# Expert weight slots over freed chunks, router inside the projection, gates before the gather's transposes, and elementwise work moved to GpSimd

## The chip, the cores and the metric

One NeuronCore of a Trainium2 chip runs the whole program. The metric is the device time of one execution in microseconds (us), as the median of several runs. The engines are TensorE (PE, its weight loads shown as PEld), VectorE (DVE), ScalarE (ACT), GpSimd (POOL) and SyncE (SP), which here only starts transfers.

## The reference, cut to what matters

The reference is one decoder layer for 1024 prompt tokens and 32 sample tokens of width 1024: three mixers side by side, one output projection, a norm, a mixture of 32 experts, a second norm.

```python
q_a, k_a, v_a, u_b, q_c = jnp.split(x @ w_in, SPLITS, axis=-1)
# A: windowed attention, 8 heads x 64, three dilations, combined by their denominators
# B: trailing means over 2/4/8/16 positions minus the token, a map per group, a scale
# C: attention into 256 memory tokens, 4 heads x 64
mix = jnp.concatenate([attn, pool, memo], axis=-1) @ w_o
h1 = layer_norm(DN_ALPHA * x + mix, ln1_g, ln1_b)
# experts: best of 4 groups, then the best 2 of its 8 experts
gate = p_group * one_hot(group) * softmax(best two) * one_hot(best two)
y = sum over experts of (silu(h1 @ w_gate) * (h1 @ w_up) * gate) @ w_down
out = layer_norm(DN_ALPHA * h1 + y, ln2_g, ln2_b)
```

## The kernel before, in words

The program is written engine by engine. Each engine runs its own list in order; semaphores tie the lists together. A product that needs more than one pass is made of a rounded high part (cast by ScalarE) and a low remainder (a subtraction on VectorE): high x high, high x low, low x high.

**Input projection** (`proj`, L306 to L338, PE loop at L679): eight banks of results in turn, evacuated by VectorE and ScalarE alternately.

**Attention**: `units` (L397) lists 48 units: 4 pairs of window heads x 8 query blocks ("w"), then 2 pairs of memory heads x 8 ("c"). For a unit, PE forms `scores`, VectorE takes the minimum with the bias (`mins`, L1247), ScalarE the exponential (`exps`, L1040), VectorE divides by the denominator (`divided`, L1268, whose reciprocal is L1274 and whose scaling is L1276), PE transposes in `items` of up to two key blocks, ScalarE or VectorE copies these out of PSUM (L510), PE forms `values`, and ScalarE stores the heads (`o_out`). PE runs two units ahead with the scores. The work of the sample tokens and of the pooling is strewn among the units as `extra` steps (L418): pooling products from unit 5 on, the first sample scores ("ss", 0) in unit 10. Their operands are made by VectorE in `sample_queries` (L1229, called in unit 2) and `pool_differences` (L1207, units 3 and 4) from running sums that POOL makes first (L1659). The weight of the output projection is split during units 40 to 47 (`WO_SPLIT_AT`): ScalarE casts (L1093), VectorE subtracts (L1391).

**Output projection and routing** (PE loop at L898): nine chunks of 128 tokens (the last of 32). For chunk c, PE forms `mix(c, 0)`, transposes h1 of the chunk before, forms `mix(c, 1)`, then the `router` of the chunk before and the `rank` of the one before that. VectorE runs `first_norm(c)` (L1401), the remainder of the heads two chunks ahead (`cat_rest`), `chosen(c - 1)` (L1423, the two experts of each token) and `placed(c - 2)` (L1454, their places). After the last chunk it makes the gather's indices (L1486), the gate values (`gate_values`, L1496) and the remainders of the first expert's weights (`weights_rest`, L1516).

**Experts** (PE loop at L978): the tokens of expert e are gathered by POOL's indirect transfer (L1695), transposed (L939), split, multiplied with gate and up weights (4 slots of loads, `GUF`, 2 of high parts, `GUH`), activated, multiplied with the down weights (5 slots, `WD`), and scattered by POOL (L1699). SP loads weights as slots come free (L609 to L633). PE's `gates()` (L918) turns the gate values into one factor a row; it stands behind the first gather's transposes.

**Last norm** (L1012, L1179, L1628): the two expert rows of a token are added by PE, or by VectorE for chunks 0, 4 and 8; ScalarE forms mean, squares and root; VectorE finishes; SP stores.

Of the kernel before, what the change touches and what calls it, by code (L numbers as in the profile page):

```python
# [113 lines left out]
def build(nc, I, O):  # L114
    ctx = ExitStack()
    with ctx:
# [16 lines left out]
        CATH, CATL = overlay("cat_high", 8448, KT, TOK), overlay("cat_low", 18576, KT, TOK)  # L133
        GU_AT, GUH_AT = (0, 18576, 27024, 37520), (4096, 22672)
# [3 lines left out]
        XGL = [overlay(f"xg_low{s}", (34064, 13312)[s], KT, CAP) for s in range(2)]  # L138
# [62 lines left out]
        WD = [at(x, 2, D) for x in (11264, 44688, 46736, 48784, 41616)]  # L201
        XG = [at(x, D) for x in (31120, 32144, 50832, 35472, 36496)]
        SIL = [at(8192 + 256 * s, DE) for s in range(2)]
        ACTV = [at(8704 + 256 * s, DE) for s in range(2)]
        AT = [at(15872 + 256 * s, 2, P) for s in range(2)]
        YS = [at(9216 + D * s, D) for s in range(2)]
        OXGT, OSIL = at(20624, KT, P), at(8192, 2, P)

        GB2 = at(0, 2, D)
# [32 lines left out]
        s_sum, s_pool = sem("s_sum"), sem("s_pool")  # L242
# [6 lines left out]
        s_dve, s_pl = sem("s_dve"), sem("s_pl")  # L249
# [19 lines left out]
        s_zero, s_ysum, s_vsum = sem("s_zero"), sem("s_ysum"), sem("s_vsum")  # L269
# [11 lines left out]
        PE_SUM = [c for c in range(CH) if c % 4]  # L281

        def row_sum(c):

            if c % 4 == 0:
                return YP[c][:, 0, :]
            j = PE_SUM.index(c)
            return PS[:, 1024 * (j % 4):1024 * (j % 4) + 1024]

        def summed(eng, c):  # L290

            if c % 4:
                eng.wait_ge(s_ysum, PE_SUM.index(c) + 1)
            else:
                eng.wait_ge(s_vsum, c // 4 + 1)
# [94 lines left out]
        def cat_parts(c):  # L390

            return tuple(t[:, :, c * P:c * P + rows(c)] for t in (CAT, CATH, CATL))
# [54 lines left out]
        def score_at(u, s):  # L447

            return 1024 * s + (512 * (u % 2) if units[u][0] == "c" else 0)
# [39 lines left out]
        R0 = 13600 + 324  # L489
        RE = [at(17920 + CH * NE * k, CH, NE) for k in range(2)]  # L490
        RVT = [at(17184 + CH * NE * k, CH, NE) for k in range(2)]
        RVG = [at(R0 + 576 + CH * NE * k, CH, NE) for k in range(2)]
        RX = at(R0 + 1440, CH, NE)
# [30 lines left out]
        def _(sp):  # L524
# [76 lines left out]
            for c in range(CH):  # L601
# [10 lines left out]
            for c in range(CH - 2, CH):  # L612
                store_h1(c)
            load_dn(sp, 0)
            for e in (1, 2):
                for half in range(2):
                    load_gu(sp, e, half)
                load_dn(sp, e)
            sp.wait_ge(s_ht, 2 * CH)
            sp.wait_ge(s_h1d, 16 * CH)  # L620
            for half in range(2):
# [1162 lines left out]
```

## Time and profile before

| | |
|---|---|
| median of 3 runs | 992.29 us (992.18 to 996.69) |
| profiled execution: its own time | 994.26 us |
| profiled execution: span from first to last instruction | 992.4 us |
| mean granted TensorE clock | 0.953 |
| PE busy | 902.3 us (91%) |
| VectorE busy | 578.0 us (58%) |
| ScalarE busy | 387.9 us (39%) |
| POOL busy | 186.9 us (19%) |
| chain that ended last | PE 82%, VectorE 10%, ScalarE 3%, DMA 3%, issue 2% |

How to read it: the span runs through five stages in order: input projection (to about 213 us), attention (to 454), output projection (to 579), routing (to 619), experts (to 944), last norm. A busy share of the whole span is a mean over them; what a change in a stage is worth is read in that stage's windows and timeline. In a timeline row stand the start, the length, engine, line, operation, the tiles written and read, how many instructions, and in brackets how long the engine sat idle before and what released it. The clock is the share of TensorE's full speed that was granted.

### The profile page before, as it was taken

Reading aid. Unit: us, or ns where it says so; the run is one execution under the profiler, and the core shown is the slowest. Engines: PE = TensorE matmul, PEld = TensorE weight load, DVE = VectorE, ACT = ScalarE, POOL = GpSimd, SP = SyncE. Lnnn points to the kernel's source line nnn. Section 1 sums busy time; section 2 is a strip of 40 time slices with the busy share of each in tenths; the row PEclk is TensorE's granted clock in tenths of the full one; section 3 lists DMA queues with packets and bytes.
Section 4 is the critical chain, followed back from the end, with each engine's and each line's share of the span. In section 5 each row is a group of like instructions: output and inputs, shape, how many; then the busy total and the mean of one; then the engine's idle time right before and its main releaser. Section 6 shows DMA issues by size and latency. Waiting matters only on the chain.

```text
span 992.4 us, 13499 instructions
## 1 busy us (share of the span) xinstructions
PE 902.3 (91%) x5178; PEld 649.0 (65%) x5178; DVE 578.0 (58%) x1178; ACT 387.9 (39%) x739; POOL 186.9 (19%) x85
## 2 busy tenths in 40 slices
PE   6999999987899999868999985999999999999944
PEld 6999879963555545536888864666666666666521
DVE  6202020038665665684687775578787878787438
ACT  5202020024455645472111022464646464645136
POOL 0000000050000000000000003155555555555200
PEclk9999999998999999997999975999999999999967
DMA  9999999299776857507742069899999999997285
GB/s 355 305 351 362 369 344 344 90 359 265 255 290 241 298 168 245 203 24 261 254 170 85 27 233 332 304 348 366 361 353 361 348 360 371 364 371 270 84 313 221
DMA packets 54850, 273.51 MB, mean 276 GB/s; under 512 B 13985, under 2 KB 16545, under 8 KB 39681
## 3 DMA queue, kind: packets, MB, share of 16 engines
q1 hardware_dynamic: 46016, 247.97, 69.7%
q0 software_dynamic: 8768, 24.66, 7.1%
q8 instruction: 43, 0.70, 0.3%
q14 instruction: 23, 0.18, 0.1%
HBM read 256.33 MB, written 95.30 MB: 354 GB/s over the span
## 4 chain that ended last, share of the span: by engine, by line
PE 82%; DVE 10%; ACT 3%; DMA 3%; issue 2%; SPq 0%; DVEq 0%; POOLq 0%; ACTq 0%
PE psum L667 75%; PE psum L726 4%; PE psum L939 2%; DVE back L1276 1%; DMA back<-h_d,back 1%; ACT back L510 1%; DVE back L1258 1%; DMA middle<-pair_d 1%; DVE stats L1261 1%; PE psum L865 1%; ACT back L1049 1%; DVE front L1284 1%; DVE front L1286 1%; PE psum L962 1%; DVE back L510 0%
## 5 line engine op out<-in xcount | busy, mean ns | idle before, releaser
L1699 POOL DMA_INDIRECT pair_d<-front,back x32 | 134.7, 4208 | 167.7 <-DVE front L1540 167.7
L667 PE MATMUL psum<-back,front 128*64 128x128 f32 (+1 forms) x904 | 151.6, 360 | 5.3 <-ACT back L510 4.4
L667 PEld LDWEIGHTS psum<-back,front 128*64 128x64 f32 (+1 forms) x904 | 71.3, 148 | 61.0 <-issue 52.4
L667 PE MATMUL psum<-gu_high,xg_high 128*112 128x512 f32 x256 | 103.9, 406 | 0.9 <-DVE xg_low L1525 0.9
L667 PE MATMUL psum<-gu_high,xg_low 128*112 128x512 f32 x256 | 101.9, 398 | 0.0
L667 PE MATMUL psum<-x_high,w_high 128*128 128x352 f32 x288 | 93.9, 326 | 8.3 <-DVE w_low L376 8.3
L667 PE MATMUL psum<-gu_low,xg_high 128*112 128x512 f32 x256 | 101.1, 395 | 0.0
L667 PE MATMUL psum<-x_low,w_high 128*128 128x352 f32 x288 | 93.2, 324 | 0.0
L667 PE MATMUL psum<-x_high,w_low 128*128 128x352 f32 x288 | 93.1, 323 | 0.0
L667 PE MATMUL psum<-front 64*128 64x256 f32 (+5 forms) x320 | 79.8, 521 | 10.8 <-DVE stats L1258 10.5
L1540 DVE SCALAR_TENSOR_TENSOR front<-psum,back 112x512 f32<-112x512 f32 x64 | 45.1, 747 | 68.8 <-PE psum L667 68.8
L510 ACT COPY back<-psum 128x512 f32<-128x512 f32 (+1 forms) x88 | 46.9, 547 | 84.6 <-PE psum L726 84.5
L1520 DVE TENSOR_TENSOR gu_low<-back,gu_high 128x1024 fp32r<-128x1024 f32 x64 | 74.0, 1219 | 0.0
L726 PE MATMUL psum<-consts,back 128*128 128x128 f32 x352 | 60.9, 294 | 13.0 <-DVE back L1276 13.0
L1145 ACT ACTIVATE front<-psum 112x256 f32<-112x256 f32 x32 | 12.3, 385 | 152.8 <-PE psum L667 152.8
L1679 POOL MEMSET back<- 128x1024 f32 x2 | 1.8, 949 | 366.5 <-PE psum L667 366.5
L1202 DVE TENSOR_SCALAR front<-psum 128x352 f32<-128x352 f32 (+5 forms) x26 | 13.8, 533 | 98.0 <-PE psum L667 98.0
L726 PEld LDWEIGHTS psum<-consts,back 128*128 128x128 f32 x352 | 37.9, 144 | 42.1 <-issue 38.7
L667 PEld LDWEIGHTS psum<-front 64*128 64x128 f32 (+2 forms) x320 | 32.4, 190 | 47.9 <-issue 32.2
L1131 ACT CAST gu_high<-back 128x1024 fp32r<-128x1024 f32 x64 | 62.5, 1056 | 1.5 <-DMA back<-w_gu 1.4
L667 PE MATMUL psum<-wo_high,cat_high 128*128 128x512 f32 (+1 forms) x144 | 58.9, 409 | 3.1 <-DVE cat_low L1396 3.1
L667 PEld LDWEIGHTS psum<-x_high,w_high 128*128 128x128 f32 x288 | 54.7, 190 | 8.4 <-DVE w_low L376 8.3
(209 smaller groups left out, 1682.8 us busy)
## 6 DMA issues: line engine op xcount, KB each, us to landing
back<-w_gu SPq DMA_DIRECT2D x32, 1024.0 KB, 15.9
out_win_k_s<-cache_win_k SPq DMA_DIRECT2D x16, 2044.0 KB, 13.7
out_win_v_s<-cache_win_v SPq DMA_DIRECT2D x16, 2044.0 KB, 12.3
back<-w_down SPq DMA_DIRECT2D x25, 1024.0 KB, 15.1
front<-w_gu SPq DMA_DIRECT2D x16, 1024.0 KB, 13.2
middle<-w_gu SPq DMA_DIRECT2D x16, 1024.0 KB, 13.9
back<-winkT SPq DMA_DIRECT2D x8, 1792.0 KB, 7.3
back<-cache_win_v SPq DMA_DIRECT2D x8, 1024.0 KB, 7.5
```

The costliest lines, as they stand in the source:

```text
L510: return copy(PTB[n % 4].rearrange("p a b -> p (a b)")[:, 0:w], bank(4 + n % 2)[:, 0:w])
L667: return nc.tensor.matmul(out, lhsT, rhs, start=start, stop=stop, skip_group_check=True)
L726: last = nc.tensor.transpose(b[:, (2 * j + s) * P:(2 * j + s) * P + P], SP[(u % 3) * 2 + s][:, kb * P:kb * P + P], ident)
L865: last = nc.tensor.transpose(bank(4 + hf)[:, j * P:j * P + m], H1[0:m, c, k * P:k * P + P], ident[0:m, 0:m])
L939: last = nc.tensor.transpose(bank(hf)[:, j * P:j * P + CAP], XG[e % 5][0:CAP, k * P:k * P + P], ident[0:CAP, 0:CAP])
L962: last = nc.tensor.transpose(bank(6)[:, f * P:f * P + CAP], ACTV[e % 2][0:CAP, f * P:f * P + P], ident[0:CAP, 0:CAP])
L1131: nc.scalar.copy(GUH[e % 2][:, k, :], GUF[e % 4][:, k, :]).then_inc(s_wh, 1)
L1145: nc.scalar.activation(SIL[e % 2][0:CAP, :], bank(2 + e % 2)[0:CAP, 0:DE], ACT.Silu).then_inc(s_sil, 1)
L1202: proj_out(n, lambda to, src: V_.tensor_scalar(to, src, proj[n][4], None, ALU.mult)).then_inc(s_pe_d, 1)
L1520: V_.tensor_tensor(GUL[e % 4][:, k, :], GUF[e % 4][:, k, :], GUH[e % 2][:, k, :].bitcast(F32), ALU.subtract).then_inc(s_wl, 1)
L1540: V_.scalar_tensor_tensor(YS[e % 2][0:CAP, h], bank(4 + n)[0:CAP, :], GS[0:CAP, e:e + 1], XG[e % 5][0:CAP, h], ALU.mult, ALU.add).then_inc ...
L1699: G.indirect_dma_start(pair_d, bass.IndirectOffsetOnAxis(ap=IDX[0:CAP, NE + e:NE + e + 1], axis=0), YS[e % 2][0:CAP, :], None, bounds_chec ...
```

## The change

- **Memory plan.** The heads are split into blocks by chunk (`cat_parts`), the low parts in a place of their own under h1. So the heads' place is free once all nine remainders are formed, and each chunk's high part is free after its product. The slots of the expert weights (`GU_AT`, `GUH_AT`, `WD`) are laid over these. SP loads the first experts' weights during chunks 5 to 8 instead of after chunk 8.
- **PE's order.** `mix` is cut in 3 + 5 of its 8 steps; `rank(c - 2)` stands inside the first half, `router(c - 1)` inside the second. `gates()` stands ahead of the first gather's transposes.
- **VectorE's order.** `chosen(c - 1)` stands ahead of `first_norm(c)`, `placed(c - 1)` behind it; the heads' remainders run four chunks ahead; the first expert's weight remainders are formed within chunks 7 and 8 (ScalarE's casts of them before the root of chunk 8); gate values come directly behind the indices, the pair indices after them.
- **Moved to POOL.** Pooling differences (each scaled and subtracted in two instructions), sample queries, and all eight remainders of w_o.
- **Memory heads.** One minimum and one reciprocal for both heads of a unit; the exponentials wait for both minima.
- **Small things.** Dummy exponential and root on ScalarE ahead of the first real one; chunk 1 of the last norm added by VectorE.

The diff, cut to its core:

```diff
-        CATH, CATL = overlay("cat_high", 8448, KT, TOK), overlay("cat_low", 18576, KT, TOK)
-        GU_AT, GUH_AT = (0, 18576, 27024, 37520), (4096, 22672)
+        CATH, CATL = overlay("cat_high", 8448, 1, KT * TOK)[:, 0], overlay("cat_low", 35472, 1, KT * TOK)[:, 0]
+        GU_AT, GUH_AT = (8448, 18576, 37520, 27024), (22672, 4096)
...
-        WD = [at(x, 2, D) for x in (11264, 44688, 46736, 48784, 41616)]
+        WD = [at(x, 2, D) for x in (12544, 41616, 44688, 46736, 48784)]
...
-        PE_SUM = [c for c in range(CH) if c % 4]
+        OWN_SUM = (0, 1, 4, 8)
+        PE_SUM = [c for c in range(CH) if c not in OWN_SUM]
...
-            return 1024 * s + (512 * (u % 2) if units[u][0] == "c" else 0)
+            return 512 * s + 1024 * (u % 2) if units[u][0] == "c" else 1024 * s
...
                 if c >= 2:
+                    if c == CH - 1:
+                        sp.wait_ge(s_ht, 2 * 6)
+                        sp.wait_ge(s_h1d, 16 * 6)
                     store_h1(c - 2)
+                if c == 5:
+                    sp.wait_ge(s_mix, 4)
+                    for half in range(2):
+                        load_gu(sp, 0, half)
+                if c == 6:
+                    sp.wait_ge(s_lo, len(splits) + CH)
+                    for half in range(2):
+                        load_gu(sp, 1, half)
+                if c == 7:
+                    sp.wait_ge(s_mix, 6)
+                    load_dn(sp, 0)
+            for half in range(2):
+                load_gu(sp, 2, half)
+            store_h1(CH - 2)
             sp.wait_ge(s_mix, CH)
             for half in range(2):
-                load_gu(sp, 0, half)
...
+                load_gu(sp, 3, half)
+            store_h1(CH - 1)
+            load_dn(sp, 2)
+            load_dn(sp, 3)
...
+            first, second = range(0, 3), range(3, KT)
             for c in range(CH):
-                mix(c, 0)
+                mix(c, 0, first)
+                if c >= 2:
+                    rank(c - 2)
+                mix(c, 0, second)
                 if c:
                     h1_transposes(c - 1)
-                mix(c, 1)
+                mix(c, 1, first)
                 if c:
                     router(c - 1)
-                if c >= 2:
-                    rank(c - 2)
+                mix(c, 1, second)
+            rank(CH - 2)
             pe.wait_ge(s_r, CH - 1)
-            for c in range(CH - 3):
+            for c in range(CH - 2):
                 positions(c)
             h1_transposes(CH - 1)
             router(CH - 1)
-            rank(CH - 2)
-            positions(CH - 3)
+            positions(CH - 2)
             rank(CH - 1)
-            positions(CH - 2)
             positions(CH - 1)
...
-            pe.wait_ge(s_idx, 1)
+            gates()
             gather_transposes(0)
-            gates()
...
+            for c in range(CH):
+                m = rows(c)
+                if c >= 1:
+                    h1t_copy(c - 1)
+                if c == CH - 1:
+                    act.wait_ge(s_lo, len(splits) + CH)
+                    weights_rounded(0)
...
-            weights_rounded(0)
+            weights_rounded(1)
+            nc.scalar.activation(MV2[:, 0, 3:4], EPSC, ACT.Exp).then_inc(s_root, 1)
...
-                else:
-                    V_.tensor_reduce(MN[:, x:x + 1], ps[:, 0:N_MEM], AX.X, ALU.min).then_inc(s_min, 1)
+                elif s:
+                    dve.wait_ge(s_S, x + 1)
+                    both = PS[:, score_at(u, 0):score_at(u, 0) + 1024].rearrange("p (a n) -> p a n", a=2)[:, :, 0:N_MEM]
+                    V_.tensor_reduce(MN[:, x - 1:x + 1], both, AX.X, ALU.min).then_inc(s_min, 2)
...
-                if u == 2:
-                    sample_queries()
-                if u == 3:
-                    pool_differences(0)
-                if u == 4:
-                    pool_differences(1)
                 for e in extra[u]:
                     x_out(e)
-                for k in WO_SPLIT_AT.get(u, ()):
-                    full, high, low = wo_parts(k)
-                    dve.wait_ge(s_hi, len(splits) + k + 1)
-                    V_.tensor_tensor(low, full, high.bitcast(F32), ALU.subtract).then_inc(s_lo, 1)
...
             for c in range(CH):
+                if c:
+                    chosen(c - 1)
                 first_norm(c)
-                if c + 2 < CH:
-                    cat_rest(c + 2)
-                if c >= 1:
-                    chosen(c - 1)
-                if c >= 2:
-                    placed(c - 2)
+                if c + 4 < CH:
+                    cat_rest(c + 4)
+                if c:
+                    placed(c - 1)
+                if c == CH - 2:
+                    weights_rest(0, (0, 1))
+            weights_rest(0, (2, 3))
             chosen(CH - 1)
-            placed(CH - 2)
-            placed(CH - 1)
...
+            for t in range(2):
+                for g in range(2):
+                    r = slice(64 * g, 64 * g + 64)
+                    src = (PA, PBUF)[g]
+                    step(G.tensor_tensor(PA[r, t, UH:UH + 16], src[r, t, UH:UH + 16], pool_inv[r, t, 0:16], ALU.mult))
+                    step(G.tensor_tensor(PA[r, t, UH:UH + 16], PA[r, t, UH:UH + 16], UP[r, t, UH:UH + 16], ALU.subtract))
+                    step(G.tensor_scalar(PA[r, t, UH + 16:UH + SEQ], src[r, t, UH + 16:UH + SEQ], pool_inv[r, t, 16:17], None, ALU.mult))
+                    step(G.tensor_tensor(PA[r, t, UH + 16:UH + SEQ], PA[r, t, UH + 16:UH + SEQ], UP[r, t, UH + 16:UH + SEQ], ALU.subtract))
+                pool.sem_inc(s_pool, 1)
...
+            step(G.memset(at(47760, 1536), 0.0))
...
+            for k in range(KT):
+                full, high, low = wo_parts(k)
+                pool.wait_ge(s_hi, len(splits) + k + 1)
+                G.tensor_tensor(low, full, high.bitcast(F32), ALU.subtract).then_inc(s_wol, 1)
+                pool.wait_ge(s_wol, k + 1)
```

## Rows read from the trace of the kernel before

**Rows 1.** Windows: length; busy PE, PEld, DVE, ACT, POOL; clock; DMA share; GB/s.

```profile
225.00:250.00 25.00, 16.53 (x114) 8.78 (x110) 23.02 (x67) 10.10 (x23) 0.00 (x0) 0.86 0.91 249
425.00:450.00 25.00, 15.82 (x131) 10.23 (x132) 22.72 (x60) 18.66 (x51) 0.00 (x0) 0.92 0.01 1
...
579.30:619.20 39.90, 23.48 (x136) 22.18 (x135) 28.32 (x89) 12.53 (x17) 9.59 (x10) 0.54 0.98 345
```

**Rows 2.** Timeline, VectorE in units 2 to 5: queries, next minimum, a pooling product.

```profile
225.89 1.34 DVE L1231 MEMSET back<- 128x1536 f32 x1 [0.27 <-issue]
...
231.24 0.96 DVE L1258 CUSTOM_DVE_ANT_0 back<-psum,back 128x768 f32<-128x768 f32 x1
...
236.41 1.27 DVE L1215 SCALAR_TENSOR_TENSOR middle<-middle,consts,front 64x1008 f32<-64x1008 f32 x1
```

**Rows 3.** Timeline, VectorE in cross attention: copies two units apart, a pair of minima.

```profile
423.45 0.69 DVE L510 COPY back<-psum 128x512 f32<-128x512 f32 x1 [0.81 <-PE psum L726]
...
425.64 0.75 DVE L1261 TENSOR_REDUCE stats<-psum 128x1 f32<-128x256 f32 x2
...
428.34 0.69 DVE L510 COPY back<-psum 128x512 f32<-128x512 f32 x1 [1.03 <-PE psum L726]
...
434.41 0.69 DVE L510 COPY back<-psum 128x512 f32<-128x512 f32 x1
```

**Rows 4.** Timeline, POOL's running sums: a long one and the shortest.

```profile
208.16 2.36 POOL L1664 TENSOR_TENSOR middle<-middle 128x1025 f32<-128x1025 f32 x1
...
212.57 0.26 POOL L1664 TENSOR_TENSOR back<-back 128x32 f32<-128x32 f32 x1
```

**Rows 5.** Timeline, POOL beside VectorE's remainders, then alone.

```profile
600.51 2.74 POOL L1706 MEMSET back<- 128x1024 f32 x3
...
600.63 4.68 DVE L1520 TENSOR_TENSOR gu_low<-front,gu_high 128x1024 fp32r<-128x1024 f32 x4
...
641.42 4.54 POOL L1699 DMA_INDIRECT pair_d<-front,back  x1 [33.81 <-DVE front L1540]
...
943.98 0.93 POOL L1699 DMA_INDIRECT pair_d<-front,back  x1 [3.66 <-DVE front L1540]
```

**Rows 6.** Timeline, PE in one chunk: transposes, half a chunk from its start, router, rank.

```profile
515.88 1.04 PE L865 MATMUL psum<-consts,back 128*128 128x128 f32 x8
516.67 0.47 PE L667 MATMUL psum<-wo_high,cat_high 128*128 128x512 f32 x1
...
522.29 1.87 PE L667 MATMUL psum<-front,back 128*128 128x36 f32 x16
523.99 0.61 PE L667 MATMUL psum<-stats,consts 128*128 128x32 f32 x4
```

**Rows 7.** Timeline, from the projection's end to the first expert, VectorE, then PE.

```profile
579.27 1.21 DVE L1408 SCALAR_TENSOR_TENSOR back<-back,psum 32x1024 f32<-32x1024 f32 x1 [3.52 <-PE psum L667]
...
584.64 0.14 DVE L1431 CUSTOM_DVE_ANT_0 back<-psum,routing 128x4 f32<-128x4 f32 x1
...
588.98 0.18 DVE L1459 CUSTOM_DVE_ANT_0 stats<-front,psum 128x32 f32<-128x32 f32 x1
...
589.84 0.14 DVE L1431 CUSTOM_DVE_ANT_0 back<-psum,routing 32x4 f32<-32x4 f32 x1
...
596.63 0.19 DVE L1486 TENSOR_SCALAR stats<-psum 128x32 f32<-128x32 f32 x1 [1.23 <-PE psum L667]
...
610.28 1.37 DVE L1525 TENSOR_TENSOR xg_low<-psum,xg_high 128x448 fp32r<-128x448 f32 x2 [4.98 <-ACT xg_high L1138]
...
608.70 1.73 PE L939 MATMUL psum<-consts,back 112*128 112x112 f32 x8 [12.11 <-DMA back<-h_d,back]
610.22 1.06 PE L667 MATMUL psum<-stats,consts 128*128 128x32 f32 x4
...
619.17 0.77 PE L667 MATMUL psum<-gu_high,xg_high 128*112 128x512 f32 x1
```

**Rows 8.** Timeline, ScalarE at the last norm of chunk 1.

```profile
962.25 1.02 ACT L1185 ACTIVATE front<-psum 128x1024 f32<-128x1024 f32 x1 [3.78 <-PE psum L667]
```

More of the change, by code:

```diff
@@ L137, in build @@
         XGH = [overlay(f"xg_high{s}", (33168, 16896)[s], KT, CAP) for s in range(2)]
-        XGL = [overlay(f"xg_low{s}", (34064, 13312)[s], KT, CAP) for s in range(2)]
+        XGL = [overlay(f"xg_low{s}", (34064, 14592)[s], KT, CAP) for s in range(2)]
         arenas = [(lo, hi, ctx.enter_context(nc.sbuf_tensor(name, [P, hi - lo], F32))) for name, lo, hi in
@@ L1100, in cat_rounded @@
                 nc.scalar.copy(high, full).then_inc(s_hi, 1)
-            cat_rounded(0)
-            cat_rounded(1)
+            for c in range(4):
+                cat_rounded(c)
             def h1t_copy(c):
@@ L1112, in h1t_copy @@
                                    bank(4 + hf).rearrange("p (j n) -> p j n", j=4)[:, :, 0:m]).then_inc(s_hte, 1)
-            for c in range(CH):
-                m = rows(c)
-                if c >= 1:
-                    h1t_copy(c - 1)
-                act.wait_ge(s_mv, c + 1)
-                nc.scalar.activation(MV[0:m, c, 2:3], MV[0:m, c, 1:2], ACT.Sqrt, bias=EPSC[0:m, :]).then_inc(s_std, 1)
-                if c + 2 < CH:
-                    cat_rounded(c + 2)
-            h1t_copy(CH - 1)
             def weights_rounded(e):
@@ L1177, in _ @@
                 act.nop()
+            nc.scalar.activation(MV2[:, 0, 3:4], EPSC, ACT.Sqrt).then_inc(s_root, 1)
             for c in range(CH):
@@ L1271, in divided @@
                 x = 2 * u + s
-                p = SP[(u % 3) * 2 + s][:, 0:w]
+                if kind == "c" and s == 0:
+                    return
+                first = x if kind == "w" else x - 1
                 dve.wait_ge(s_exp, x + 1)
-                V_.reciprocal(RD[:, x:x + 1], DEN[:, x:x + 1]).then_inc(s_rd, 1)
+                V_.reciprocal(RD[:, first:x + 1], DEN[:, first:x + 1]).then_inc(s_rd, x + 1 - first)
                 dve.wait_ge(s_rd, x + 1)
-                V_.tensor_scalar(p, p, RD[:, x:x + 1], None, ALU.mult).then_inc(s_norm, 1)
+                for y in range(first, x + 1):
+                    p = SP[(u % 3) * 2 + y % 2][:, 0:w]
+                    V_.tensor_scalar(p, p, RD[:, y:y + 1], None, ALU.mult).then_inc(s_norm, 1)
             def normalised(c):
@@ L1396, in cat_rest @@
                 V_.tensor_tensor(low, full, high.bitcast(F32), ALU.subtract).then_inc(s_lo, 1)
-            cat_rest(0)
-            cat_rest(1)
+            for c in range(4):
+                cat_rest(c)
             def first_norm(c):
@@ new lines, in _ @@
+            for t in range(2):
+                for g in range(2):
+                    r = slice(64 * g, 64 * g + 64)
+                    src = (SA, SBF)[g]
+                    step(G.tensor_scalar(SA[r, t, :, PB:PB + DT], src[r, t, :, PB:PB + DT], pool_inv[r, t, 16:17], None, ALU.mult))
+                    step(G.tensor_tensor(SA[r, t, :, PB:PB + DT], SA[r, t, :, PB:PB + DT], US[r, t, :, PB:PB + DT], ALU.subtract))
+            pool.sem_inc(s_pool, 1)
+            step(G.memset(at(47760, 1536), 0.0))
```

158 lines of the change are left out of this document (65 added, 93 removed).

## The prediction

> **What bounds the kernel now.** I read the windows by stage first [rows 1]: in which stretches TensorE (PE) is short of work, and which engine is full there. Two stretches of the attention stand out. From 225 to 250 us VectorE (DVE) is busy for 23.0 of 25.0 us and PE for 16.5, at a granted clock of 0.86; from 425 to 450 us VectorE is busy for 22.7, ScalarE (ACT) for 18.7, PE for 15.8. The third is the routing between the output projection and the first expert, 579.3 to 619.2 us: PE is busy for 23.5 of 39.9 us at a clock of 0.54. The timelines then say what fills these stretches. In the first, VectorE builds the sample queries (225.89 until the minimum of unit 5 starts at 231.24) and four long pooling products of 1.27 us [rows 2]. In the second, two units of cross attention take 4.89 us from copy to copy, and 6.07 us where VectorE also forms two remainders of w_o [rows 3]. In the third, the first gather lands at 608.70, and the products for the gates then hold PE from 610.22 until the first expert starts at 619.17 [rows 7].
>
> **1. Pooling and sample queries leave VectorE.** Removed are 231.24 - 225.89 = 5.35 us and 4 x 1.27 = 5.1 us, some 10.4 us of a VectorE that is full [rows 1, 2]. PE cannot gain more than it idles there, 25.0 - 16.5 = 8.5 us, unless its clock also recovers; it gains at least the 5.35 us that it waits for in one piece. I take 8.5 us; the ends are 5.4 and 10.4.
> The same work appears on POOL, split in two (a scaling, a subtraction): 8 long instructions, priced by POOL's sum of 1025 elements at 2.36 us, and 40 short ones at 0.26 us [rows 4], 18.9 + 10.4 us; with a memset near 1 us [rows 5] and the waits between them some 33 us, from 212.8 us on. That ends near 246. The pooled values are read from unit 5 on, a tile at a time, and the queries in unit 10. Unit 5 is reached at 231 [rows 2], less the gain, and five units follow before the tenth: POOL would be late only if these took under 5 us each, and then cost what it is late. I take nothing.
>
> **2. The remainders of w_o go to POOL, minima and reciprocals are paired.** Two remainders lengthen two units by 6.07 - 4.89 = 1.18 us [rows 3]; eight give at most 4.7 us. But ScalarE, with 18.7 of 25 us, comes next and keeps its casts [rows 1], so I take half, 2.4 us (ends 0 and 4.7). On POOL a remainder costs about 2.36 us, less than a unit, so each is done before the next cast; the last ends some 2.4 us after its cast, and the projection asks for it only after 21 products. The paired minimum saves at most one of two instructions that take 0.75 us together [rows 3], yet the first exponential now waits for both heads; up to 0.4 us a unit either way, 6 us over 16 units. One gain stands against one wait of the same size: I take nothing for it.
>
> **3. Router inside the projection.** A half chunk on PE takes 5.62 us (24 products), the transposes 0.79, the router 1.70 and the rank about 0.5: two halves and these are 14.2 us a chunk, with no gap [rows 6]. Nothing of it is removed. What changes is the order on VectorE: the choice of experts, 4.34 us (584.64 to 588.98), now stands ahead of the norm, 5.37 us [rows 7]. This closes a loop: router, choice, norm, transposes 0.79, three eighths of a half 2.1, router 1.70. It adds up to 14.3 us, and with some 0.35 us of handovers to 14.65, against 14.2 on PE. I expect PE to wait about 0.5 us at the transposes of seven chunks, 3.5 us (ends 0 and 6). The last router and one rank also move ahead of the end of the projection, 2.2 us. So the projection ends 5.7 us later than before, measured from its start.
> From its end to the indices it was 596.63 - 579.27 = 17.4 us [rows 7]. Now the last choice but one starts 3.2 us ahead of that end (five eighths of a half, less handovers), one placing (588.98 to 589.84, 0.86) is gone from the tail, half of the first expert's remainders, 4.68 / 2 = 2.3 us [rows 5], comes into it, and two short steps of some 0.25 us: 17.4 - 3.2 - 0.9 + 2.3 + 0.5 = 16.1. The indices are 5.7 - 1.3 = 4.4 us later.
>
> **4. Gates in the gather's wait.** From indices to first expert it was 619.17 - 596.63 = 22.5 us. Now the gate values follow the indices (0.4 us, then eight short steps, 2.4 us by the length of such steps in the choice), then the gate products for 8.95 us at the same low clock, then the transposes and the rounding, from 608.70 to 610.28 + 1.37, 2.95 us [rows 7]. The gates end 0.4 + 2.4 + 8.95 = 11.75 us behind the indices, the gather now lands 608.70 - 596.63 = 12.1 behind them: nearly even, so the one hides the other, and the later of the two counts: 12.1 + 2.95 = 15.0 us. The gain is 22.5 - 15.0 = 7.5, less 4.4: **3.1 us** for parts 3 and 4 (ends -2 and 8).
>
> **5. Weight slots, loads, table loads.** The loads of experts 0 to 3 move ahead on SP's queue, among the loads of x and stores of h1. Behind the new waits on that queue stand only rows of x two chunks ahead and stores read by the gather much later. The first expert's weights were ready before the gather landed (their remainders ran from 600.63 for 4.68 us [rows 5]), so earlier weights give nothing by themselves: what ends last is choice, indices and gates. The expert loop is unchanged and takes the same time. If the last store of h1 came late behind the weights, the gather would wait; from the end of the last norm (584.64) to the indices there are 12 us [rows 7].
>
> **6. Last norm.** ScalarE waits 3.78 us for PE's sum of chunk 1 [rows 8]. VectorE takes over that sum, but PE then starts the sum of chunk 2 from rest, and most of the wait reappears there; a table load before the first root also goes. I take 1 us (ends 0 and 3.8).
>
> **Sum:** 8.5 + 2.4 + 0 + 3.1 + 0 + 1.0 = 15.0 us. The profiled execution spans 992.4 us and took 994.26; the median of the runs is 992.29, so the span is the base: 992.3 - 15.0 = **977.3 us**.
>
> **The open cost: POOL beside VectorE.** No row shows POOL computing on SBUF operands while VectorE does. Two rows come near. Memsets on POOL, 2.74 us for three, ran beside VectorE's four remainders, which took 4.68 us; neither is stretched. A scatter that POOL issues beside such remainders takes 4.54 us, and 0.93 with VectorE quiet [rows 5]: there the two do hold each other up, and POOL loses. Both leave VectorE unhurt, so the sum has nothing for it.
> The Trainium skill (SBUF — State Buffer, "Who interferes with whom") has a rule that speaks against this change: VectorE and GpSimd share one pair of SBUF ports under an exclusive lock, and whichever starts first keeps it for the whole instruction, if VectorE scales from SBUF to SBUF or has two SBUF inputs. The scatter's row agrees with such a lock; no row shows VectorE losing by it. By that rule the time would be that of the first rival.
>
> **Rivals.**
> First, POOL's long instructions stand in front of VectorE's divisions, which read and write SBUF and which the transposes wait for. If a division meets a running product in two thirds of the cases and waits half of 2.36 us, eight units at the end lose 6.3 us and the first units some 4: about 10, **987 us**. For it: the scatter's row. Against: the memset's.
> Second, the slower side: the same blocking with whole products in front. There are 16 long ones; each that stands fully before a division costs 2.36 us. At seven of them (16.5 us) the gain is gone; at eleven they cost 26 us, **1003 us**. It needs POOL to win nearly always, which nothing here shows.
> Third, the loop of part 3 has slack (the choice hides wholly) and the first stretch gives 10.4: 3.5 + 2 + 3 more, **968 us**.
> Fourth, the change relieves less than it seems: after VectorE the latency from unit to unit binds, part 1 gives 5.4, parts 2 and 6 nothing, 3 and 4 give 1: **986 us**.
>
> **How the numbers follow.** A measurement of this kernel can tell about 0.5%, 5.0 us, from no change. Forecast 0.50, first rival 0.25, second 0.07, third 0.10, fourth 0.08. The first and fourth lie at the 5 us line; I count half of each as faster and most of the rest as no change: faster 0.50 + 0.10 + 0.17 = 0.77, same 0.15, slower 0.08. The range reaches from the third rival, less 2 for the ends of part 2, to somewhat above the first: 966 to 991; what is outside is the second rival and the tails of the first and third.
>
> **What would show it.** Right: VectorE's share from 225 to 250 us falls and PE's idle time there goes; two units of cross attention take less than 6.07 us; gate products end before or with the transposes of the first gather; the indices are later after the projection's start, not earlier. Wrong: VectorE's divisions (L1276) longer than before while POOL computes; PE waiting for a remainder of w_o; a projection chunk that stays at 14.2 us (third rival) or goes well over 14.7.

## The result, and the profile after

After the change: median 987.34 us over nine runs (986.13 to 990.7), beside 994.07 us over nine runs of the kernel before (992.0 to 996.69). The ratio is 0.9941 with a 95% interval of 0.9925 to 0.9958: 0.6% faster, 6.7 us by the medians. Forecast were 15.0 us. Executions of one kernel lie in groups some 3 to 4 us apart (986.1 to 987.6 and 990.4 to 990.7 here), and a single stage of unchanged code differs as well from trace to trace (the second row below: 37.26 and 39.86 us in two traces with the first units of the kernel before, 35.76 to 37.30 in five with those of the changed one), so neither a ratio nor one stage settles a difference under some 2 us.

The profiled execution took 986.13 us, the lowest of the nine and 8.1 below the profiled one of before, over a span of 984.3 us at a mean clock of 0.961. POOL's share went from 19% to 24%; VectorE's and PE's hardly moved. Cut at marks that both traces have:

| stage, from mark to mark | before | after | difference |
|---|---|---|---|
| start to first minimum of the attention | 213.71 | 214.15 | +0.4 |
| to the first minimum of unit 8 | 37.26 | 35.76 | -1.5 |
| to the sample heads' copies out of cross attention (unit 36) | 168.50 | 166.55 | -2.0 |
| to the projection's first product | 34.86 | 34.20 | -0.7 |
| to the first expert's first product | 164.84 | 161.38 | -3.5 |
| to the loads of the expert rows | 328.48 | 329.49 | +1.0 |
| to the end | 44.7 | 42.8 | -2.0 |

So the attention gave some 4 us where 10.9 (8.5 + 2.4) were forecast; the rest came nearly as worked out. The last two rows belong together, since the loads' place shifts against the end of the expert loop: from the first expert to the end it is 1.0 us less (373.23 and 372.26). The first place to look is the first units. The timeline of the changed kernel there, VectorE's divisions (L1262), POOL's long products (L1657 scales, L1658 subtracts) and PE's transposes (L739), each row with its start and length:

```profile
216.75 2.30 POOL L1658 TENSOR_TENSOR middle<-middle,front 64x1008 f32<-64x1008 f32 x1
216.81 2.32 DVE L1262 TENSOR_SCALAR back<-back,stats 128x128 f32<-128x128 f32 x1
219.19 0.69 PE L739 MATMUL psum<-consts,back 128*128 128x128 f32 x2 [2.00 <-DVE back L1262]
...
219.74 2.80 POOL L1657 TENSOR_SCALAR middle<-middle,consts 64x1008 f32<-64x1008 f32 x1
220.19 0.79 DVE L1262 TENSOR_SCALAR back<-back,stats 128x256 f32<-128x256 f32 x1
...
222.62 2.31 POOL L1658 TENSOR_TENSOR middle<-middle,front 64x1008 f32<-64x1008 f32 x1
223.67 1.48 DVE L1262 TENSOR_SCALAR back<-back,stats 128x384 f32<-128x384 f32 x1
...
228.73 2.35 POOL L1658 TENSOR_TENSOR middle<-middle,front 64x1008 f32<-64x1008 f32 x1
229.27 2.10 DVE L1262 TENSOR_SCALAR back<-back,stats 128x512 f32<-128x512 f32 x1
231.52 0.81 PE L739 MATMUL psum<-consts,back 128*128 128x128 f32 x4 [2.03 <-DVE back L1262]
...
234.73 2.43 POOL L1658 TENSOR_TENSOR middle<-middle,front 64x1008 f32<-64x1008 f32 x1
235.67 1.84 DVE L1262 TENSOR_SCALAR back<-back,stats 128x640 f32<-128x640 f32 x1
```

A division of 128x128 that starts 0.06 us behind a POOL subtraction takes 2.32 us and ends just after it (219.13 and 219.05). Undisturbed it takes 0.29 us, and 0.35, 0.42, 0.49 and 0.55 at 256 to 640 columns (undoing part 1, below, shows all five). Every long subtraction has such a division beside it that ends 0.08 to 0.35 us after it. Over the ten divisions of units 0 to 4 the excess over these lengths adds up to 6.9 us. PE stands 2.00 and 2.03 us for two of them. Note that the profile counts a held instruction as busy: VectorE does not look as if it waits.

The windows of the same two stretches as in [rows 1], same columns, after the change:

```profile
225.00:250.00 25.00, 20.47 (x152) 11.59 (x148) 18.11 (x37) 12.79 (x30) 21.19 (x41) 0.93 0.87 240
425.00:450.00 25.00, 14.74 (x120) 9.51 (x116) 16.54 (x32) 20.54 (x48) 18.84 (x8) 0.86 0.06 18
```

In the first, VectorE's busy time fell from 23.02 to 18.11 us and PE's rose from 16.53 to 20.47: the direction of the forecast. In the second VectorE has slack now and ScalarE is fullest. There the same thing happens with POOL's remainders of w_o. The timeline of cross attention, one remainder and VectorE's rows around it; then the answer on the heads' remainders (cat_low), whose columns are the shortest, middle and longest duration in ns:

```profile
424.82 0.69 DVE L512 COPY back<-psum 128x512 f32<-128x512 f32 x1 [1.30 <-PE psum L739]
426.71 2.36 POOL L1687 TENSOR_TENSOR wo_low<-back,wo_high 128x1024 fp32r<-128x1024 f32 x1 [177.32 <-ACT wo_high L1109]
427.85 1.63 DVE L1262 TENSOR_SCALAR back<-back,stats 128x256 f32<-128x256 f32 x2
430.29 0.69 DVE L512 COPY back<-psum 128x512 f32<-128x512 f32 x1 [0.81 <-PE psum L739]
```

```profile
L1372 DVE TENSOR_TENSOR cat_low<-middle,cat_high x4: 1210/1212/2298, 448.3 to 452.8; 128x1024 fp32r<-128x1024 f32 x4
```

A pair of divisions takes 1.63 us where 0.62 is its own time (426.22, before the first remainder). Two units take 5.47 us from copy to copy: less than the 6.07 of [rows 3], more than its 4.89 without remainders. And the first remainder of the heads, which the projection waits for, meets POOL's last remainder of w_o (447.12, 2.35 us): 2.30 us in place of 1.21, 1.1 us on the path.

PE's transposes inside the projection (compare [rows 6]):

```profile
469.04 1.09 PE L880 MATMUL psum<-consts,back 128*128 128x128 f32 x8
...
483.87 1.09 PE L880 MATMUL psum<-consts,back 128*128 128x128 f32 x8 [0.41 <-DVE back L1397]
498.69 1.09 PE L880 MATMUL psum<-consts,back 128*128 128x128 f32 x8 [0.41 <-DVE back L1397]
```

A chunk takes 14.82 us and PE waits 0.41 us for the norm: the closed loop of part 3, forecast at 14.65. Then the tail of the routing (compare [rows 7]):

```profile
597.14 0.19 DVE L1474 TENSOR_SCALAR stats<-psum 128x32 f32<-128x32 f32 x1 [1.01 <-PE psum L680]
...
598.63 1.11 POOL L1708 DMA_INDIRECT back<-h_d,back  x1 [15.32 <-issue]
599.92 1.20 PE L680 MATMUL psum<-stats,consts 128*128 128x32 f32 x4 [2.82 <-DVEq L1488]
608.02 1.06 PE L680 MATMUL psum<-front 32*128 32x32 f32 x4
609.00 1.75 PE L956 MATMUL psum<-consts,back 112*128 112x112 f32 x8
610.61 1.37 DVE L1500 TENSOR_TENSOR xg_low<-psum,xg_high 128x448 fp32r<-128x448 f32 x2 [10.01 <-ACT xg_high L1157]
612.04 0.77 PE L680 MATMUL psum<-gu_high,xg_high 128*112 128x512 f32 x1 [1.28 <-DVE xg_low L1500]
```

The gate products run from 599.92 to 609.08, inside the gather's wait, and the transposes follow at once. From the start of the indices (597.14) to the first expert it is 14.9 us, forecast 15.0, before 22.5. The indices start 146.48 us after the projection's first product, 142.30 before: 4.2 us later, forecast 4.4.

### The profile page after: what moved, and what is told of

It is laid out like the page before. It is cut to its first block, busy times and chain, and to the rows that moved or that the text cites. A ratio compares the mean times of both kernels' runs of the same rounds, so it can differ in the third digit from the quotient of the medians.

```text
span 984.3 us, 13505 instructions
## 1 busy us (share of the span) xinstructions
PE 898.5 (91%) x5170; PEld 644.5 (65%) x5170; DVE 566.0 (58%) x1098; ACT 388.0 (39%) x741; POOL 237.9 (24%) x142
## 4 chain that ended last, share of the span: by engine, by line
PE 76%; DVE 14%; ACT 4%; issue 4%; DMA 2%; SPq 0%; DVEq 0%; POOLq 0%; ACTq 0%
PE psum L680 67%; PE psum L739 4%; PE psum L956 3%; ACT back L1065 1%; DVE stats L1387 1%; DVE back L1397 1%; DVE back L1393 1%; DVE back L1262 1%; DVE back L1384 1%; ACT back L512 1%; DMA middle<-pair_d 1%; PE psum L880 1%; DVE front L1270 1%; DVE front L1272 1%; DVE back L1238 1%
## 5 line engine op out<-in xcount | busy, mean ns | idle before, releaser
L1712 POOL DMA_INDIRECT pair_d<-front,back x32 | 134.4, 4199 | 161.4 <-DVE front L1515 155.6
L739 PE MATMUL psum<-consts,back 128*128 128x128 f32 x352 | 61.3, 295 | 14.9 <-DVE back L1262 14.8
L739 PEld LDWEIGHTS psum<-consts,back 128*128 128x128 f32 x352 | 38.0, 144 | 44.1 <-issue 38.7
L1687 POOL TENSOR_TENSOR wo_low<-back,wo_high 128x1024 fp32r<-128x1024 f32 x8 | 18.8, 2356 | 181.2 <-ACT wo_high L1109 181.2
L1047 ACT ACTIVATE front<-psum 128x352 f32<-128x352 f32 (+4 forms) x25 | 11.6, 467 | 122.0 <-PE psum L680 122.0
```

Source lines behind the costliest of these rows:

```text
L739: last = nc.tensor.transpose(b[:, (2 * j + s) * P:(2 * j + s) * P + P], SP[(u % 3) * 2 + s][:, kb * P:kb * P + P], ident)
L1047: proj_out(n, lambda to, src: nc.scalar.activation(to, src, ACT.Copy, scale=proj[n][4])).then_inc(s_pe_a, 1)
L1687: G.tensor_tensor(low, full, high.bitcast(F32), ALU.subtract).then_inc(s_wol, 1)
L1712: G.indirect_dma_start(pair_d, bass.IndirectOffsetOnAxis(ap=IDX[0:CAP, NE + e:NE + e + 1], axis=0), YS[e % 2][0:CAP, :], None, bounds_chec ...
```

## The experiments

The diffs are cut to their core.

**Part 1 undone.** Pooling differences and sample queries go back to VectorE; the rest is the changed kernel.

```diff
-            (POOL) differences, memset, 24 copies
+                if u == 2:
+                    sample_queries()
+                if u == 3:
+                    pool_differences(0)
+                if u == 4:
+                    pool_differences(1)
```

> Pooling differences and sample queries are back on VectorE, as before the change; everything else is the changed kernel. Theory A (POOL's two-input products hold up VectorE's divisions for about 6.5 us in units 0 to 5, so part 1 gave only 2.3 us): time goes up by 2 to 3 us to about 989.5, the divisions of units 0 to 5 are back at 0.3 to 0.6 us, the PE work after unit 6 starts 2.3 us later than in the changed kernel. Rival B (the forecast's size: part 1 is worth 8.5 us and something later took it back): the time goes up by 6 us or more.

Measured: 990.0 us (ratio to before 0.9958, 0.9942 to 0.9975), 2.7 above the changed kernel's median. No division of units 0 to 4 is over 0.55 us. Two of them:

```profile
216.23 0.29 DVE L1302 TENSOR_SCALAR back<-back,stats 128x128 f32<-128x128 f32 x1
...
224.52 0.49 DVE L1302 TENSOR_SCALAR back<-back,stats 128x512 f32<-128x512 f32 x1
```

From the first minimum to unit 8 it is 37.35 us, and to unit 36 205.15, 2.8 more than in the changed kernel's own trace (202.31). The five traces with the changed kernel's first units lie between 202.3 and 205.4, though, and by the ratios the difference is 1.7 us. So part 1 gave some 2 to 3 us, a size that is not sharp; 8.5, taken back later, is ruled out.

**One input in place of two.** POOL scales a second time where it subtracted.

```diff
-  step(G.tensor_tensor(PA[r, t, UH + 16:UH + SEQ], PA[...], UP[...], ALU.subtract))
+  step(G.tensor_scalar(PA[r, t, UH + 16:UH + SEQ], PA[...], pool_inv[r, t, 16:17], None, ALU.mult))
```

> The four long subtractions of the pooling on POOL (64x1008, two inputs from SBUF) are replaced by scalings of the same tile (one input); the subtraction of the token itself is left out, so the pooled values differ. POOL stays as busy (2.8 us in place of 2.35 each). Theory A (it is the two-input form that holds the division for the whole instruction): the longest division of units 0 to 5 falls from 2.3 us to 0.8 or less, PE's waits for divisions go, and the PE work after unit 6 starts 4 to 6 us earlier than in the changed kernel. Rival B (any POOL instruction beside VectorE slows it, or VectorE's relief is not what PE lacked): divisions stay over 1.5 us, or they shorten and that work starts within 1 us of where it does now.

Measured: 983.1 us (0.9884, 0.9863 to 0.9905); to unit 8 it is 31.9 us, 3.9 less than in the changed kernel. The timeline of that stretch:

```profile
217.15 2.80 POOL L1658 TENSOR_SCALAR middle<-middle,consts 64x1008 f32<-64x1008 f32 x1
217.20 1.12 DVE L1262 TENSOR_SCALAR back<-back,stats 128x128 f32<-128x128 f32 x1
...
223.63 2.81 POOL L1658 TENSOR_SCALAR middle<-middle,consts 64x1008 f32<-64x1008 f32 x1
223.85 1.09 DVE L1262 TENSOR_SCALAR back<-back,stats 128x384 f32<-128x384 f32 x1
...
230.16 3.07 POOL L1658 TENSOR_SCALAR middle<-middle,consts 64x1008 f32<-64x1008 f32 x1
231.81 0.55 DVE L1262 TENSOR_SCALAR back<-back,stats 128x640 f32<-128x640 f32 x1
```

Theory A holds in the main: no division is held for a whole product although POOL is busier. But "0.8 or less" was wrong: divisions that start with a one-input product take up to 1.12 us and end 1.2 to 1.4 us into it, and one in its middle (231.81) takes its own 0.55. PE still waits 0.59 to 0.94 us for some divisions, and the gain is at the lower edge of the 4 to 6 us expected; to unit 36 it is 2.4 us. Routing differs with the pooled values here, so only the attention is read from this run.

**Another form of the division.** POOL is left as it is; VectorE's instruction changes in units 0 to 7.

```diff
-  V_.tensor_scalar(p, p, RD[:, y:y + 1], None, ALU.mult)
+  V_.tensor_scalar(p, p, RD[:, y:y + 1], None, ALU.mult, ALU.add, accum_out=MV2[:, 1, 0:1])
```

> In units 0 to 7 VectorE's division also sums its result into an unused column; POOL's work is the changed kernel's. The same operands, another form of the instruction. Theory A with the skill's rule (only a form of VectorE that reads or writes through the second pair of ports is held up): no division of units 0 to 5 is over 1.2 us although it runs at one element a cycle (about 0.9 us at 128x640 in place of 0.55), none ends with the end of a POOL product, and the PE work after unit 6 starts 1 to 5 us earlier. Rival (every VectorE instruction that reads SBUF is held up beside POOL's two-input products): divisions of 1.5 to 2.5 us remain and the time is the same or longer.

Measured: 983.6 us (0.9896, 0.9879 to 0.9913), 3.7 below the changed kernel; to unit 8 it is 32.9 us, 2.9 less. Divisions and POOL's products in its timeline:

```profile
216.01 2.32 POOL L1661 TENSOR_TENSOR middle<-middle,front 64x1008 f32<-64x1008 f32 x1
216.04 0.35 DVE L1263 TENSOR_SCALAR_CACHE_REDUCE back<-back,stats 128x128 f32<-128x128 f32 x1
...
221.83 0.61 DVE L1263 TENSOR_SCALAR_CACHE_REDUCE back<-back,stats 128x384 f32<-128x384 f32 x1
221.91 2.32 POOL L1661 TENSOR_TENSOR middle<-middle,front 64x1008 f32<-64x1008 f32 x1
...
230.92 2.80 POOL L1660 TENSOR_SCALAR middle<-middle,consts 64x1008 f32<-64x1008 f32 x1
231.72 0.88 DVE L1263 TENSOR_SCALAR_CACHE_REDUCE back<-back,stats 128x640 f32<-128x640 f32 x1
```

This is the clearest test: at 216.04 a division starts 0.03 us behind a two-input product and takes 0.35 us, as one at 215.58 beside the end of a one-input product. At 256 columns it takes 0.48 us inside a two-input product (217.62) and 0.48 with POOL idle (417.57 in the run on cross attention below). The same operands, slower by itself (0.88 against 0.55 at 640 columns), and never held. So it is not reading SBUF beside POOL that costs, but the form of the instruction. The Trainium skill (SBUF — State Buffer, "Who interferes with whom") says just this: the form of a scaling that also writes out its accumulator does not enter the two-port mode and so does not meet GpSimd on the shared ports. The trace agrees.

**Whole subtractions.** Two long ones of 128 partitions in place of four of 64, each behind both scalings of its tile; the short subtractions are merged in the same way.

```diff
-  for g in range(2): step(G.tensor_tensor(PA[r, t, ...], PA[r, t, ...], UP[r, t, ...], ALU.subtract))
+  step(G.tensor_tensor(PA[:, t, UH:UH + SEQ], PA[:, t, UH:UH + SEQ], UP[:, t, UH:UH + SEQ], ALU.subtract))
```

> The pooling's subtractions on POOL cover 128 partitions in one instruction in place of two of 64: two long two-input products in place of four; the scalings stay four. Theory A (each long two-input product costs VectorE up to 2.3 us): the held-up time of the divisions in units 0 to 5 falls from some 6.5 to some 3 us, the PE work after unit 6 starts 2 to 4 us earlier, the time falls by as much, to 983 to 985. Rival (the number of POOL's products doesn't matter): the time stays within 1 us.

Measured: 983.1 us (0.9888, 0.9869 to 0.9906), 4.2 below the changed kernel. To unit 8 it is 31.0 us, 4.7 less; the excess of the divisions of units 0 to 5 is 3.4 us. That is more than the excess removed (6.9 - 3.4 = 3.5), and in this stretch the clock is higher. But to unit 36 the saving is 3.2 us: at 290 to 300 us the granted clock is 0.83 in this run and 1.00 in the changed kernel. Windows of the changed kernel, then of this run, then of the run with the other division; the third number from the end is the granted clock:

```profile
220.00:230.00 10.00, 9.26 (x50) 4.63 (x50) 8.01 (x22) 4.87 (x14) 9.48 (x6) 0.75 1.08 365
230.00:240.00 10.00, 7.69 (x53) 4.66 (x53) 6.99 (x11) 4.69 (x11) 8.91 (x12) 0.83 0.68 119
```

```profile
220.00:230.00 10.00, 8.14 (x66) 4.90 (x66) 8.14 (x21) 4.73 (x13) 9.46 (x6) 1.00 1.12 346
230.00:240.00 10.00, 7.67 (x56) 4.08 (x54) 6.73 (x13) 4.88 (x13) 8.32 (x22) 1.00 0.24 21
```

```profile
220.00:230.00 10.00, 9.31 (x66) 5.36 (x64) 7.55 (x24) 4.77 (x13) 9.48 (x6) 0.83 1.09 326
```

Where the granted clock is below 1.00 it is a mix of its two levels, 1.2 and 2.4 GHz. It falls behind each of PE's two waits of 2 us in the changed kernel, and with whole subtractions it stays at 2.4 GHz here. But with the other division, where PE's longest wait from 212 to 224 us is 0.87 us, it falls as well, from 216 to 224 us. So the held divisions are not shown to be what lowers the clock; no run tried it by itself.

**Gates alone.** The kernel before with two lines of PE's list exchanged.

```diff
-            gather_transposes(0)
             gates()
+            gather_transposes(0)
```

> The kernel before the change, with one edit: PE runs the gate products ahead of the first gather's transposes. Gate values are ready near 600.5 us there, the gather lands near 608.7. Theory (part 4 alone is worth what parts 3 and 4 were said to give before the projection's price): indices to first expert falls from 22.5 to about 16 us, since the products (8.95 us) end near 609.5 and transposes and rounding follow (about 3 us); the time falls by 6 to 7 us, to 985.5 to 988, as much as the whole change gave. Rival: the experts wait for something else that was late as well (weights, their remainders) and the time falls by under 3 us.

Measured: 988.2 us (0.9936, 0.9917 to 0.9956): as much as the whole change. The tail of its routing:

```profile
597.26 0.19 DVE L1487 SCALAR_TENSOR_TENSOR back<-psum,stats 128x32 uint32<-128x32 f32 x1
...
602.18 7.04 PE L667 MATMUL psum<-front,back 128*128 128x32 f32 x32
609.15 1.06 PE L667 MATMUL psum<-front 32*128 32x32 f32 x4
610.13 1.75 PE L939 MATMUL psum<-consts,back 112*128 112x112 f32 x8
...
613.17 0.77 PE L667 MATMUL psum<-gu_high,xg_high 128*112 128x512 f32 x1 [1.28 <-DVE xg_low L1525]
```

From the projection's first product (455.62) to the first expert it is 157.55 us, 7.3 less than before and 3.8 less than in the changed kernel. So part 4 is worth some 7 us and part 3 costs some 4 (this stretch is 161.3 to 162.7 us in the traces with the changed routing whose loop is closed). The first expert waits for its tokens (xg_low), not for weights, though these are loaded as late as before: part 5 gives nothing, as taken.

**Router behind two eighths.**

```diff
-                mix(c, 1, first)
+                mix(c, 1, range(0, 2))
                 if c:
                     router(c - 1)
-                mix(c, 1, second)
+                mix(c, 1, range(2, KT))
```

> The changed kernel with the router's products placed behind two eighths of the second half chunk in place of three. Theory (a loop router, choice, norm, transposes, eighths, router sets the chunk at 14.83 us, PE's own work at 14.2): the loop falls by one eighth, 0.7 us, to 14.13, so the chunk becomes 14.2 us, PE's wait at the transposes (0.42 to 0.46 us) goes, and the time falls by 7 x 0.63 = 4.4 us, to about 983. Rival (PE waits for something else at the transposes, such as ScalarE's copies): the chunk stays at 14.8 us and the time within 1 us.

Measured: 983.0 us (0.9893, 0.9871 to 0.9915), 4.3 below the changed kernel. PE's transposes in its timeline:

```profile
469.04 1.09 PE L880 MATMUL psum<-consts,back 128*128 128x128 f32 x8
483.29 1.04 PE L880 MATMUL psum<-consts,back 128*128 128x128 f32 x8
497.50 1.04 PE L880 MATMUL psum<-consts,back 128*128 128x128 f32 x8
```

The wait is gone, the chunk is 14.21 us, and from projection to first expert it is 156.9 us (161.4 in the changed kernel). The loop is shown. With the loop open, part 3 is level with the gates alone: 156.9, 157.3 and 158.4 us in the three runs with this edit, 157.55 there.

**Remainders of w_o back on VectorE**, one a unit, the paired minima kept.

```diff
-            (POOL) G.tensor_tensor(low, full, high.bitcast(F32), ALU.subtract).then_inc(s_wol, 1)
+                for k in WO_SPLIT_AT.get(u, ()):
+                    V_.tensor_tensor(low, full, high.bitcast(F32), ALU.subtract).then_inc(s_wol, 1)
```

> The changed kernel with the eight remainders of w_o back on VectorE, one a unit, as before the change; the paired minima stay. Theory (part 2 gave 1.4 us by the traces, because POOL's remainders hold up VectorE's divisions by about 1 us in two units and the first remainder of the heads by 1.1 us): the time rises by 1 to 2 us, to 988.5 to 989.5. Rival (the hold-ups eat the whole gain): no change within 0.5 us, or faster. By the forecast's term it would rise by 2.4.

Measured: 987.9 us (0.993, 0.9911 to 0.9949): no change that this can tell, the rival's case and not the theory's. From the copies of unit 36 to the projection it is 33.30 us, against 34.20 with POOL and 34.86 before the change. By these traces the pairing gave 1.6 us and the move cost 0.9, but the unchanged code of this stretch also took 33.25 us once (in the run with the other division) and that of before 33.92 (gates alone), so neither amount is sharp. What moved is plain: two units take 5.80 us in place of some 5.5, but behind the last copy the projection starts after 7.55 us in place of 8.85.

**Another division in cross attention.** As above, for the units of the memory heads.

```diff
+                    if kind == "c":
+                        V_.tensor_scalar(p, p, RD[:, y:y + 1], None, ALU.mult, ALU.add, accum_out=MV2[:, 1 + y % 2, 0:1])
```

> The changed kernel with the cross attention's divisions in the form that also sums into an unused column (0.48 + 0.08 us in place of 0.35, not held up by POOL in the run on the first units). Theory: no division of units 40 to 47 is over 0.6 us, two units take 5.0 in place of 5.5 us, and the output projection starts 1 to 2 us earlier; the time falls by 1 to 2 us, to 985.5 to 986.5. Rival (ScalarE's casts and exponentials bind these units): divisions shorten but two units still take about 5.5 us and the time stays within 0.5 us.

Measured: 987.0 us (0.9922, 0.9903 to 0.9941), 0.3 below by the medians, 1.9 by the ratios: not told apart in the time. In the trace two units take 4.9 us throughout:

```profile
431.77 0.69 DVE L512 COPY back<-psum 128x512 f32<-128x512 f32 x1 [0.98 <-PE psum L739]
436.72 0.69 DVE L512 COPY back<-psum 128x512 f32<-128x512 f32 x1 [0.81 <-PE psum L739]
```

From unit 36 to the projection it is 32.40 us, 1.8 less. From unit 8 to 36, where the slower form runs with POOL idle, it is 0.8 more, which is within the spread of that stage. The hold-up is what lengthened these units, not ScalarE.

**Last norm as before.**

```diff
-        OWN_SUM = (0, 1, 4, 8)
+        OWN_SUM = (0, 4, 8)
-            nc.scalar.activation(MV2[:, 0, 3:4], EPSC, ACT.Sqrt).then_inc(s_root, 1)
```

> The changed kernel with its last norm as before: PE adds the rows of chunk 1, and ScalarE loads the table of its root behind the first chunk's squares. Theory (part 6 gave the 2.0 us by which the two profiled ends differ more than the loads of the expert rows): the time from the first of these loads to the end rises by 1.5 to 2.5 us, the time to 989 to 990. By the forecast's term it rises by 1.0. Rival: the profiled difference was the clock's, and it rises by under 0.5.

Measured: 989.2 us (0.9941, 0.9924 to 0.9959), 1.8 above the changed kernel by the medians, level with it by the ratios: inconclusive as a time. From the loads of the expert rows to the end it is 44.5 us, against 42.8 with the change, but that stage is 42.6 to 44.0 us in the other traces with the changed last norm and 43.6 in the run with the gates alone, which has the old one. Counted from the first expert's first product it is 0.8 us more (373.1 against 372.3). In the changed kernel ScalarE still waits 3.80 us for a sum of PE, now that of chunk 2.

**Three mends in one**: whole subtractions, the other division in units 0 to 7, the router behind two eighths.

> Three mends of the changed kernel in one: whole subtractions on POOL, the summing form of the division in units 0 to 7, the router behind two eighths. The first two cure the same hold-ups, so they don't add: attention 4 to 5 us shorter, projection 4.4 us shorter, 8.5 to 9.5 us in all, to 978 to 979. Rival: the time after the projection takes some of it back (first expert's weights later than the gather), 981 to 983.

Measured: 978.8 us (0.9843, 0.9821 to 0.9866), as expected. The split in its trace is not: the start of the projection comes 2.6 us sooner after the first minimum and the first expert 3.0 sooner after that, where 4 to 5 and 4.4 were expected; its profiled execution (980.63 us) lies 1.9 above the median, the changed kernel's 1.2 below.

**Five mends**: these, the other division in cross attention, and the split of w_o two units earlier.

```diff
-        WO_SPLIT_AT = {40: (0,), 41: (1,), 42: (2,), 43: (3,), 44: (4,), 45: (5,), 46: (6,), 47: (7,)}
+        WO_SPLIT_AT = {38: (0,), 39: (1,), 40: (2,), 41: (3,), 42: (4,), 43: (5,), 44: (6,), 45: (7,)}
```

> The three mends, and two for the end of the attention: the cross attention's divisions in the summing form, and the split of w_o two units earlier (units 38 to 45), so that POOL's last remainder doesn't stand before VectorE's first remainder of the heads (2.30 us there in place of 1.21). Theory: the projection starts 2 to 3 us earlier than with three mends, 1.1 of it from the remainder; time 975.5 to 977. Rival (ScalarE binds there): only the 1.1 us and the casts that leave the tail show, 977 to 978.

Measured: 976.9 us (0.9818, 0.9799 to 0.9837), the fastest here: 1.8% below the kernel before, 10.4 us below the changed one. The answer on the heads' remainders, durations in ns as above:

```profile
L1375 DVE TENSOR_TENSOR cat_low<-middle,cat_high x4: 1218/1218/1226, 446.1 to 449.6; 128x1024 fp32r<-128x1024 f32 x4
```

None is held any more. The projection starts 1.3 us earlier than with three mends, below the 2 to 3 expected, and the ranges of the two kernels' times overlap (977.8 to 982.2 and 976.0 to 979.3).

## Why the prediction was wrong

- **Part 1 is where it failed**, with 8.5 us in the sum (ends 5.4 and 10.4) and some 2 to 3 measured. The step is "The open cost": it read the memset's and the scatter's rows as "Both leave VectorE unhurt, so the sum has nothing for it". In the memset's row POOL reads nothing, and in both rows VectorE subtracts, where the endangered instruction was a scaling from SBUF to SBUF. The rows were near in time and not in kind, and the scatter's row did not settle who holds whom: in the same trace a gather that POOL issues beside these remainders takes 0.99 us (604.05), as with VectorE quiet, while one takes 2.06 in the run with the gates alone (604.46). What the runs showed in place of nothing: POOL's long products, the four subtractions above all, held VectorE's divisions for 6.9 us in units 0 to 4, and PE waited for them. The rule of the Trainium skill (SBUF — State Buffer, "Who interferes with whom") that the prediction cited against itself was the better guide: the first rival's mechanism. That the time also came out at its 987 us is partly luck, for it put 6.3 us on the last eight units and 4 on the first, and the larger loss was in the first; the fourth rival, with another mechanism, had 986. Relieved of hold-ups, part 1 is worth some 6 to 7 us (990.0 with part 1 undone, less 983.6 with the other division and 983.1 with whole subtractions): even then under 8.5, but inside its ends.
- **Part 2**: 2.4 forecast, 0.7 measured in the trace, and by other hands: as far as these traces tell, the pairing that was taken as nothing gave the gain, and the move to POOL gave none. "the projection asks for it only after 21 products" was right of w_o's last remainder; what it missed is the heads' first remainder on VectorE, which POOL's last remainder of w_o holds up for 1.1 us.
- **Part 3**: right in its mechanism and close in size: 14.65 us a chunk forecast, 14.82 measured; indices 4.4 us later forecast, 4.2 measured.
- **Part 4**: right: 22.5 to 15.0 forecast, 14.9 measured; parts 3 and 4 together 3.1 forecast, 3.5 measured.
- **Part 5**: right, nothing. **Part 6**: 1.0 forecast, 0.8 to 1.0 measured from the first expert to the end; most of the wait came back in front of chunk 2, as worked out.
- POOL's list was said to end near 246 and not to be late: it ended at 249.4, and nothing waited for it.
- Of the signs named, "VectorE's divisions (L1276) longer than before while POOL computes" decided. The range (966 to 991) held the time. A slip without weight: the third rival's sum gives 968.8, not 968.

## What to carry to other kernels

Before work is moved to GpSimd, look not only at whether it ends in time but at which VectorE instructions run beside it: a short SBUF-to-SBUF scaling on the critical path can last as long as the GpSimd product that it meets, and the profile shows it as busy and not as waiting. Fewer and wider two-input products, or a form of the VectorE instruction that is not held, gave back some 4 us here. And take a large change apart: exchanging two lines (the gates) was worth as much as the whole, whose other parts nearly cancelled.

## What had not been expected of the hardware

- A one-input product on POOL (2.80 us) holds a division that starts with it until 1.2 to 1.4 us after the product's own start, and one near its end until just past it (222.86 to 223.75, the product ending at 223.54); in the middle a division takes its own time (0.55 at 231.81). All three are from the run with one input. The Trainium skill (SBUF — State Buffer, "Who interferes with whom") says of the one that comes second that it "fully blocks", until the first is done: for two-input products the rows agree, for one-input products they differ.
- On POOL a scaling of 64x1008 takes longer (2.80 us) than a subtraction with two inputs of the same size (2.30 to 2.43).
- VectorE's subtraction with two SBUF inputs is held as well (2.30 in place of 1.21 us beside a POOL remainder), while the minimum, with one input in PSUM and one in SBUF, is not: 0.69 us at 128x512 inside a subtraction (222.86), as with POOL idle (219.38, part 1 undone).
